# FFN down products: products grouped by stationary tile instead of by accumulator bank

## The diff under test

Within one row block `b`, `down` no longer finishes bank `j = 0` before it begins bank `j = 1`. It multiplies the high hidden half by the high weights into both banks, then the high half by the low weights into both, then the low half by the high weights into both. Of the twelve products of a step the last one into the first bank is then the fifth instead of the third, into the second the sixth as before, into the third the eleventh instead of the ninth, and into the fourth the twelfth. The number of products, their operands, the waits ahead of them and the signal after the last one are the same. `last_downs` and everything outside the FFN are untouched.

```diff
                     for b in range(NB):
                         h = (hhi[:, s, b * P:(b + 1) * P], hlo[:, s, b * P:(b + 1) * P])
+                        for part in range(2):
+                            for j in range(2):
+                                nc.tensor.matmul(ps[:, 2 * b + j, :], h[0], w(s, FRONT + j * 512, 512)[part],
+                                                 start=f == 0 and part == 0, stop=False)
                         for j in range(2):
-                            t = three(ps[:, 2 * b + j, :], h, w(s, FRONT + j * 512, 512), f == 0, f == NF - 1)
+                            t = nc.tensor.matmul(ps[:, 2 * b + j, :], h[1], w(s, FRONT + j * 512, 512)[0],
+                                                 start=False, stop=f == NF - 1)
                             if f == NF - 1 and (b, j) != (1, 1):
                                 t.then_inc(acc_mm, 1)
                     t.then_inc(back_done, 1)
```

## What the kernel has to compute

```python
def swiglu(x, w_gate, w_up, w_down):
    return (jax.nn.silu(x @ w_gate) * (x @ w_up)) @ w_down
...
for l in range(DEPTH):
    h = h + 0.5 * swiglu(rms_norm(h, ffn1_norm[l]), ffn1_gate[l], ffn1_up[l], ffn1_down[l])
    h = h + token_mixing(...)
    h = h + 0.5 * swiglu(rms_norm(h, ffn2_norm[l]), ffn2_gate[l], ffn2_up[l], ffn2_down[l])
```

## The kernel as it stood

| | us | instructions |
|---|---|---|
| time, median of 3 runs (992.61 to 992.81) | 992.64 | |
| span of the profiled execution | 990.9 | 16489 |
| PE (matmul) busy | 982.4 (99%) | 5606 |
| PEld (weight load) busy | 839.4 (85%) | 5606 |
| share of PE in the chain that ended last | 98% | |
| DVE busy | 765.0 (77%) | 1562 |
| ACT busy | 560.1 (57%) | 1037 |
| down matmuls, L653, L654, L655 on hhi/hlo | 135.6, 135.6, 135.8 | 344 each |

### One profiled run, no edit

How to read it: one execution, slowest core, us unless ns; L and a number is a source line. 1 busy time by engine, 2 the same in 40 slices (tenths; PEclk the granted TensorE clock), 3 DMA queues, 4 the chain that set the end, 5 groups by cost and what they waited for, 6 DMA issues and landing times.

```text
span 990.9 us, 16489 instructions
## 1 busy us (share of the span) xinstructions
PE 982.4 (99%) x5606; PEld 839.4 (85%) x5606; DVE 765.0 (77%) x1562; ACT 560.1 (57%) x1037; POOL 75.3 (8%) x60
## 2 busy tenths in 40 slices
PE   9999999999999999999999999999999999999997
PEld 8888888898878888888888888889887788888886
DVE  6887777788877887777788777777887688777776
ACT  5555555565785655555455555555767756555554
POOL 4000000017100000000010000000261000000000
PEclk9999999999999999999999999999999999999999
DMA  8665555766454655555636655554654546555541
GB/s 302 217 209 185 185 187 188 253 216 195 143 191 139 223 191 190 190 190 190 191 130 213 192 190 187 189 186 133 214 185 162 184 141 222 191 190 190 190 149 43
DMA packets 38310, 184.76 MB, mean 186 GB/s; under 512 B 3920, under 2 KB 8192, under 8 KB 24064
## 3 DMA queue, kind: packets, MB, share of 16 engines
q1 hardware_dynamic: 33552, 178.60, 54.2%
q10 hardware_dynamic: 4720, 5.67, 2.0%
HBM read 183.18 MB, written 2.64 MB: 188 GB/s over the span
## 4 chain that ended last, share of the span: by engine, by line
PE 98%; DMA 1%; issue 0%; ACT 0%; POOLq 0%; POOL 0%; SPq 0%; DVE 0%; DVEq 0%; ACTq 0%
PE ps L659 34%; PE ps L660 17%; PE ps L653 13%; PE ps L655 12%; PE ps L654 12%; PE ps L946 1%; PE ps L745 1%; PE ps L673 1%; PE ps L669 1%; PE ps L670 1%; PE ps L959 1%; PE ps L937 1%; PE ps L933 1%; DMA X<-x 1%; PE ps L963 0%; PE ps L1015 0%
## 5 line engine op out<-in xcount | busy, mean ns | idle before, releaser
L659 PE MATMUL ps<-xboth,whi 128*128 128x512 f32 x1440 | 508.5, 395 | 0.0
L660 PE MATMUL ps<-xboth,wlo 128*128 128x256 f32 x1440 | 403.6, 280 | 0.0
L659 PEld LDWEIGHTS ps<-xboth,whi 128*128 128x128 f32 x1440 | 270.0, 188 | 64.6 <-issue 0.7
L660 PEld LDWEIGHTS ps<-xboth,wlo 128*128 128x128 f32 x1440 | 272.0, 189 | 3.4
L1168 DVE TENSOR_TENSOR wlo<-raw,whi 128x1024 fp32r<-128x1024 f32 (+1 forms) x214 | 249.4, 1201 | 1.6 <-ACT whi L383 1.4
L383 ACT CAST whi<-raw 128x1024 fp32r<-128x1024 f32 (+1 forms) x222 | 217.6, 1029 | 13.5 <-PE ps L655 13.2
L1174 DVE TENSOR_TENSOR wlo<-raw,whi 128x1024 fp32r<-128x1024 f32 (+1 forms) x108 | 126.9, 1175 | 98.7 <-ACT whi L387 98.7
L425 ACT ACTIVATE sig<-hg 128x256 f32<-128x256 f32 x88 | 36.8, 419 | 197.6 <-DVE hg L1253 182.6
L387 ACT CAST whi<-raw 128x1024 fp32r<-128x1024 f32 (+1 forms) x112 | 112.7, 1006 | 53.8 <-PE ps L655 53.5
L655 PE MATMUL ps<-whi,hlo 128*128 128x512 f32 x344 | 135.8, 395 | 0.0
L654 PE MATMUL ps<-wlo,hhi 128*128 128x512 f32 x344 | 135.6, 394 | 0.0
(11 more groups left out here) (202 smaller groups left out, 1182.9 us busy)
## 6 DMA issues: line engine op xcount, KB each, us to landing
raw<-stream SPq DMA_DIRECT2D x111, 1024.0 KB, 5.2
raw<-stream SPq DMA_DIRECT2D x113, 512.0 KB, 3.6
decay<-table ACTq DMA_DIRECT2D x2, 1024.0 KB, 7.9
table<-table ACTq DMA_DIRECT2D x1, 1524.0 KB
X<-x SPq DMA_DIRECT2D x2, 512.0 KB, 5.4
bias<-table ACTq DMA_DIRECT2D x1, 1024.0 KB, 5.6
out<-feat SPq DMA_DIRECT2D x3, 256.0 KB, 2.3
raw<-stream SPq DMA_DIRECT2D x2, 256.0 KB, 6.3
```

Source lines behind the costliest of these rows:

```text
L659: nc.tensor.matmul(ps[:, bank, :], a[0], xboth[:, k, :], start=k == 0, stop=False)
L660: return nc.tensor.matmul(ps[:, bank, 0:S], a[1], xhi[:, k, :], start=False, stop=k == KT - 1)
```

## Timing with the edit

About level: a run takes 0.14% more time than it did.

The changed kernel takes 994.0 us (median of 20 runs, 993.76 to 994.34) against 992.66 us (20 runs, 992.4 to 992.81): 1.34 us more, a ratio of 1.0014 with a 95% interval of 1.0008 to 1.002.

The account below looks back on a forecast made before the run. The prediction took TensorE, busy for 99% of the span, to bound the kernel. Repeated tiles at 0 us and waits of about 0.4 us at three FFN ends, 1.2 us, gave 993.9 us, between 992.4 and 995.2 us.

Parts of the forecast that it names:

- A repeated stationary tile saves nothing: In the down products on TensorE: a product following one with the same stationary tile is no cheaper, 0 us.
- the rival: In the down steps: changing the bank costs too, 688 more changes add 0.9 us, to 994.8 us; slower by over 0.2%: 0.21.
- The forecast's way to a slower time: At loads of L654: 1.3 ns more gap, read as the cost of changing bank, 0.9 us over 688 more changes; chance 0.21.
- The ends of three FFNs cost about 0.4 us each: At three FFN ends: first bank finished 0.46 us later, almost no slack, so TensorE waits about 0.4 us each, 1.2 us.
- run back to back: At FFN ends: VectorE's four residual additions begin right behind the first bank and run without a break for 2.78 us.
- the forecast's cause: At three FFN ends: the first bank, finished two products (0.46 us) later, makes TensorE wait about 0.4 us each.

## Review

### Why the prediction was right in its time and wrong in one step

**The main cause.** The whole 1.34 us is three waits, one at the end of each of the first three FFNs. In the last down step of an FFN the new order finishes the third of four accumulator banks, the first of row block 1, as the eleventh product instead of the ninth, 0.46 us later. VectorE's addition of that bank into X starts that much later, and the third transpose of X on TensorE, which reads it, waits. In every one of the eight kernels run, the first transpose of row block 1 begins 0.74 to 0.75 us after the third addition begins, at each of the three ends. From the first transpose to the first product behind them it takes 2.22 us instead of 1.76, three times. With only row block 1 of that last step in the new order (18 of the 1032 down products) the kernel took 993.88 us against 992.53, 1.35 more; with every step but that last one in the new order it took 992.59, which is no loss.

**A repeated stationary tile saves nothing: right.** The forecast read this from the kernel before, where one product in three already followed a product with the same tile, had a load of its own of 188 ns, and kept the same distance to its neighbour (44 ns of gap ahead of the load, against 43 where the tile changed). After the change there are still 5606 loads, and the gaps add up to 41.2 us against 41.3. The load of 188 ns runs behind the product ahead of it, and products start about 231 ns apart, so no product is seen to wait for a load. The Trainium skill, "TensorE: Matmul & The Clock Gate", section "Step-by-step: what each phase is for", says that the load is an instruction of its own so that one can load once and multiply repeatedly, and that the next tile's load is pulled ahead to run under the current product. The trace agrees with the second (at 192.97 a product and the load for the next one begin together); of the first it shows only that this program issues a load for every product, so no run here tells what leaving one out would bring.

**A change of bank costs nothing: the rival was wrong.** The forecast's way to a slower time took 1.3 ns per change of bank from the gaps, 0.9 us in all. With 83 of 86 steps changed, 8 x 83 = 664 more changes, the time moved by 0.06 us, within the spread of either kernel. The 1.3 ns belonged to places in the step and not to the bank. Averaged over the 86 steps, the distance from one product to the next differs by place, 230.0 to 235.7 ns. The three that the estimate rested on were 230.4, 235.7 and 230.4 ns, and they are 230.4, 235.9 and 230.3 in the new order, in which all the others change bank as well and stay within 0.6 ns of what they were.

**The ends of three FFNs cost about 0.4 us each: right in size, wrong in mechanism.** The step that failed is "run back to back". The forecast saw four additions in an unbroken row of 2.78 us that began right behind the first bank, and concluded that a later first bank pushes the whole row by 0.46 us. In fact the row was paced by the banks: three products of 0.23 us finish a bank about every 0.69 us, and an addition's record is 0.69 us long, so additions that each waited for their bank looked like additions that waited for one another. Two more banks of the kernel before show it, each with the product that finishes it and its addition (from narrow windows):

```profile
193.43 0.39 PE L655 MATMUL ps<-whi,hlo 128*128 128x512 f32 x1
...
193.86 0.69 DVE L1235 SCALAR_TENSOR_TENSOR X<-ps,X 128x512 f32<-128x512 f32 x1
...
194.13 0.40 PE L655 MATMUL ps<-whi,hlo 128*128 128x512 f32 x1
...
194.57 1.38 DVE L1235 SCALAR_TENSOR_TENSOR X<-ps,X 128x512 f32<-128x512 f32 x2
```

Each addition begins 0.43 to 0.44 us after that product begins, as the first does (192.74 and 193.17). When their banks are ready additions start 0.60 to 0.61 us apart (193.32, 193.93, 194.53 with row block 0 alone changed). A late first bank is therefore partly caught up on the way to the third addition: late by 0.23 us, it makes the third late by 0.04. With the first bank one product (0.23 us) late the kernel took 992.53 us, no more than before; two products late, 993.22, 0.69 more and not 1.34; with the third bank one product late, 993.42 against 992.74, 0.68 more. The late first bank, the forecast's cause, alone accounts for half of the time. In the whole change it accounts for none of it: the third addition starts 0.03 us ahead of the first transpose, instead of 0.49, both in the whole change and with only row block 1 in the new order, where the first bank is on time. The size came out right by luck: the new order delays the third bank by the same two products as the first, and the third, which the forecast did not name as the cause, has no slack.

### What to carry to other kernels

When an order of accumulation is changed, list for each accumulator when its last product now runs, and follow that to its reader; a reorder that is free in the stream can cost at the place where the accumulators are drained, here all of its 1.34 us in 3 of 86 steps. An unbroken row of work is not proof that its members wait for one another: compare its pitch with the pitch of what feeds it, and where they are equal, delay one feeder at a time. Grouping products by stationary tile brought nothing here, where every product kept its own load and the load was hidden behind the product ahead of it; look for both before you reorder. And a wait that is shortened is worth something only if what the next engine waits for also comes earlier.

### What the runs showed of the hardware

VectorE's additions of 128x512 from PSUM have records of 0.68 to 0.69 us, but with their data ready they start 0.60 to 0.61 us apart: neighbouring records overlap by about 0.08 us, and the profile, which merges them, shows four of them in 2.48 us where 4 x 0.69 would be 2.76. With row block 0 alone in the new order:

```profile
193.32 2.48 DVE L1240 SCALAR_TENSOR_TENSOR X<-ps,X 128x512 f32<-128x512 f32 x4 [0.77 <-PE ps L820]
```

The Trainium skill, "VectorE: DVE Perf Modes", section "The DRAIN you can't avoid", says that after every operation the next waits until the pipeline is empty, and adds that an operation that is not held starts earlier; overlapping records fit the addition, but no run here shows when the pipeline was empty. Together with the pitch of the banks the overlap let a first bank that was one product late be caught up at no measurable cost.

The distance between two down products (230 to 236 ns from start to start, by place in the step) changed neither with the bank nor with the repetition of the stationary tile: twelve products took 2.55 us from the first start to the last in either order.
